# Issuing the sliding-attention block loads from GpSimd's queue instead of SyncE's

### What does this kernel compute?

```python
def project(x, norm_g, w_in, q_norm_g, k_norm_g):
    z = rms_norm(x, norm_g) @ w_in              # 1024 -> 3328 columns
    ...
    win_q = rms_norm(p[4].reshape(B, T, WIN_HEADS, HEAD_DIM), q_norm_g)
    win_k = rms_norm(p[5].reshape(B, T, WIN_KV_HEADS, HEAD_DIM), k_norm_g)
    win_v = p[6].reshape(B, T, WIN_KV_HEADS, HEAD_DIM)

def sink_attention(q, k, v, keep, dist, slopes, sink):
    s = jnp.einsum('bnqhgd,bnkhd->bnhgqk', q, k).astype(jnp.float32) * (HEAD_DIM ** -0.5)
    s = s - slopes.reshape(WIN_KV_HEADS, WIN_GROUP)[:, :, None, None] * dist
    s = jnp.where(keep[None, :, None, None], s, -jnp.inf)
    sk = sink.astype(jnp.float32).reshape(WIN_KV_HEADS, WIN_GROUP)[:, :, None, None]
    m = jnp.maximum(jnp.max(s, axis=-1, keepdims=True), sk)
    p = jnp.exp(s - m)
    p = p / (jnp.sum(p, axis=-1, keepdims=True) + jnp.exp(sk - m))
    return jnp.einsum('bnhgqk,bnkhd->bnqhgd', p.astype(v.dtype), v)
```

### What does the change do?

The two functions that load a block move, word for word but for the queue, from SyncE's program to GpSimd's. They are called at the same ticks as before. Within a tick the loads stand first in GpSimd's program, ahead of its subtractions, and the query and key loads now stand ahead of the value load, where in SyncE's program the output store and the value load came first. The stores and the other loads stay on SyncE.

```diff
     @block.sync
     def _(sp):
-        def load_block(b):
-            after(sp, scored, 2 * b)
-            cols = slice(merged(P * b), merged(P * b) + P)
-            for half, src in enumerate((s.norm_hi_q, s.norm_lo_q)):
-                r = slice(half * HD, (half + 1) * HD)
-                sp.dma_start(f32(qpart[r]), src[:, :, cols]).then_inc(block_in, 16)
...
-        def load_v_block(b):
...
             if x == ARRIVE:
                 seam.all_stored(sp)
-                load_block(0)
-                load_v_block(0)
...
             if st is not None:
                 store_o(st)
-                if st % 2 and st + 1 < STEPS:
-                    load_v_block((st + 1) // 2)
-            st = step_at(x, SOFTEN + 1)
-            if st is not None and st % 2 and st + 1 < STEPS:
-                load_block((st + 1) // 2)
...
     @block.gpsimd
     def _(pool):
+        def load_block(b):
+            after(pool, scored, 2 * b)
+            cols = slice(merged(P * b), merged(P * b) + P)
+            for half, src in enumerate((s.norm_hi_q, s.norm_lo_q)):
+                r = slice(half * HD, (half + 1) * HD)
+                pool.dma_start(f32(qpart[r]), src[:, :, cols]).then_inc(block_in, 16)
+            for half in range(2):
+                r = slice(half * HD, (half + 1) * HD)
+                pool.dma_start(f32(khi[r, :, b % 2, :]), s.norm_hi_k[:, :, cols]).then_inc(block_in, 16)
+                pool.dma_start(f32(klo[r, :, b % 2, :]), s.norm_lo_k[:, :, cols]).then_inc(block_in, 16)
+
+        def load_v_block(b):
+            after(pool, mixed, 4 * b)
+            i, j = divmod(b, QB)
+            pool.dma_start(f32(vwin[:, b % 2]).rearrange("p g c -> p (g c)"),
+                         s.win_v_parts[i, :, j * KV * P:(j + 1) * KV * P]).then_inc(v_block_in, 16)
+
         for x in range(END):
+            if x == ARRIVE:
+                seam.all_stored(pool)
+                load_block(0)
+                load_v_block(0)
+            st = step_at(x, SOFTEN + 1)
+            if st is not None and st % 2 and st + 1 < STEPS:
+                load_block((st + 1) // 2)
+            st = step_at(x, MIX1 + 1)
+            if st is not None and st % 2 and st + 1 < STEPS:
+                load_v_block((st + 1) // 2)
             n = ended(x, TURN_LAG)
```

### Where does the old version spend its time?

The page is one execution under the profiler, slowest core; times in us unless marked ns, Lnnn a source line. Parts: engine busy times, 40 slices in busy tenths (PEclk is TensorE's granted clock), DMA queues, the critical chain, the costliest instruction groups (busy, mean ns, idle before and its releaser), DMA issues.

```text
span 1488.0 us, 23500 instructions
## 1 busy us (share of the span) xinstructions
PE 1378.8 (93%) x7794; PEld 1167.1 (78%) x7794; DVE 1036.6 (70%) x1467; ACT 893.0 (60%) x1927; POOL 582.2 (39%) x481
## 2 busy tenths in 40 slices
PE   4999977999989999889998999999999999999988
PEld 3887766888878878779877998778888777777767
DVE  4666664667667676553678777888878988888931
ACT  5743333545545545343677777778777877777831
POOL 2020000200101101043656554776655776655742
PEclk9999998999999999979999999999999999999999
DMA  7125656554635546386788865765765654445633
GB/s 272 38 100 214 241 180 193 159 144 139 177 111 149 164 138 169 112 258 185 203 234 240 245 188 156 209 197 154 227 175 165 188 175 131 135 122 144 184 117 106
DMA packets 267534, 254.37 MB, mean 171 GB/s; under 512 B 22448, under 2 KB 198184, under 8 KB 266648
## 3 DMA queue, kind: packets, MB, share of 16 engines
q1 hardware_dynamic: 267416, 252.88, 57.2%
HBM read 165.84 MB, written 87.16 MB: 170 GB/s over the span
## 4 chain that ended last, share of the span: by engine, by line
PE 42%; issue 5%; POOL 3%; ACT 3%; DVE 2%; DMA 1%; SPq 0%; POOLq 0%; DVEq 0%; ACTq 0%
PE c_flow L2073 7%; PE c_flow L2074 7%; PE c_flow L2075 6%; PE c_turn L2040 6%; PE c_o L2053 4%; PE c_score L2028 4%; PE c_score L2029 3%; PE c_o L2054 3%; POOL c_weight L1852 2%; ACT cache_k_rows L1881 1%; PE c_flow L2088 1%; ACT f_keep L1878 1%; DMA gateT<-c_part 1%; PE c_score L2031 1%; ACT c_w_hi L1889 1%
## 5 line engine op out<-in xcount | busy, mean ns | idle before, releaser
L1852 POOL TENSOR_TENSOR c_weight<-cache_k_rows,f_kept 128x512 f32<-128x512 f32 (+2 forms) x320 | 306.2, 985 | 73.9 <-PE c_turn L2040 66.7
L1961 DVE TENSOR_TENSOR_SCAN f_kept<-f_keep,f_kept,c_score 128x513 f32<-128x513 f32 x192 | 245.1, 1277 | 38.7 <-ACT cache_k_rows L1881 31.1
L1359 POOL TENSOR_TENSOR f_w_lo<-f_w_raw,f_w_hi 128x1024 fp32r<-128x1024 f32 x64 | 153.5, 2399 | 252.8 <-ACT f_w_hi L1355 252.8
L1889 ACT ACTIVATE c_w_hi<-c_turn 128x512 fp32r<-128x512 f32 (+1 forms) x320 | 171.6, 537 | 104.0 <-PE c_turn L2040 100.7
L1969 DVE TENSOR_TENSOR c_w_lo<-c_turn,c_w_hi 128x512 fp32r<-128x512 f32 (+1 forms) x320 | 191.4, 598 | 56.2 <-ACT c_w_hi L1889 53.2
L1881 ACT ACTIVATE cache_k_rows<-c_score 128x512 f32<-128x512 f32 (+2 forms) x320 | 173.2, 541 | 38.2 <-POOL c_weight L1852 38.0
L104 PE MATMUL b_ps<-XH,w_w_hi 128*128 128x512 f32 (+1 forms) x480 | 178.7, 372 | 0.0
L76 POOL TENSOR_TENSOR w_w_lo<-w_w_raw,w_w_hi 128x1024 fp32r<-128x1024 f32 x18 | 43.4, 2410 | 345.2 <-ACT w_w_hi L71 345.2
L2040 PE MATMUL c_turn<-ident,c_weight 128*128 128x128 f32 x1088 | 172.7, 274 | 4.2 <-POOL c_weight L1852 3.2
L1878 ACT ACTIVATE f_keep<-c_score 128x512 f32<-128x512 f32 (+2 forms) x320 | 171.2, 535 | 7.4 <-PE c_score L2031 3.8
L106 PE MATMUL b_ps<-XH,w_w_lo 128*128 128x512 f32 (+1 forms) x480 | 169.8, 354 | 0.0
(11 more groups left out here) (238 smaller groups left out, 3140.9 us busy)
## 6 DMA issues: line engine op xcount, KB each, us to landing
f_k<-k_parts SPq DMA_DIRECT2D x80, 256.0 KB, 4.3
f_v<-v_parts SPq DMA_DIRECT2D x80, 256.0 KB, 2.7
f_w_raw<-in_w_in SPq DMA_DIRECT2D x32, 512.0 KB, 4.3
f_q<-q_parts SPq DMA_DIRECT2D x64, 256.0 KB, 5.3
f_w_raw<-in_w_out SPq DMA_DIRECT2D x32, 512.0 KB, 4.0
w_w_raw<-in_w_in SPq DMA_DIRECT2D x18, 512.0 KB, 4.7
k_parts<-b_part SPq DMA_DIRECT2D x16, 512.0 KB, 3.1
v_parts<-b_vpart SPq DMA_DIRECT2D x16, 512.0 KB, 3.4
```

Source lines behind the costliest of these rows:

```text
L1852: pool.tensor_tensor(weight[:, u.number % 2, j, 0:n], take[:, j, 0:n], kept[:, j, 1:n + 1], ALU.mult).then_inc(weighted, 1)
L1889: act.activation(w_hi[n][:, cols], turn_ps[c % 2][:, cols], ACT.Copy).then_inc(hi_ready, 1)
L1961: dve.tensor_tensor_scan(kept[:, j, down], keep[:, c % 2, down], score[c % 2][:, 0:1].to_broadcast([P, n]), above, ALU.mult, ALU.bypass).t ...
```

### What were the times without the change?

| | us |
|---|---|
| median time of 3 runs | 1496.17 |
| lowest, highest | 1492.26, 1497.48 |
| span of the profiled execution | 1488.0 |
| TensorE matmul busy | 1378.8 (93%) |
| VectorE busy | 1036.6 (70%) |
| ScalarE busy | 893.0 (60%) |
| GpSimd busy | 582.2 (39%) |
| DMA, share of 16 engines in hardware queue q1 | 57.2% |

### Did it help?

The kernel now needs 3.3% more time.

The changed kernel takes 1545.46 us, the median of 4 runs (1543.32 to 1548.86), against 1496.83 us for the kernel before (1492.26 to 1500.71): 48.6 us longer, a ratio of 1.0334 with a 95% interval of 1.0303 to 1.0365.

The account below looks back on a forecast made before the run. The prediction took TensorE as the bound; weighing a cheap GpSimd issue against late query and key loads (23 us, or 62 us) and some 5 us of held-up GpSimd work, it took +26 us: 1522 us, range 1489 to 1570.

Parts of the forecast that it names:

- The forecast of slower: Whole kernel: the change makes it slower, chance 0.65, against faster 0.18 and same 0.17.
- the 26 us of this forecast: Whole kernel: time added, taken by weighing a cheap issue on GpSimd against late query and key loads and held-up GpSimd work.
- TensorE in order sets the end of this part: From about 235 to 625 us: TensorE, busy 67.68 of 70.00 us, runs in order, so a late block stalls projection and attention.
- the price of an issue on GpSimd: Block loads: at 1.3 us an issue, 1.5 us late, 23 us over 15 blocks; queries at twice that, 62 us in all.
- the slack: Query and key loads: the sixth lands near 423.6, and the next scores want it near 424.
- 6.4 us in all: Waits on block loads before the change: 3.9 us before the score matmuls and 2.5 us before the value matmuls.
- The prediction's 5 us: GpSimd's 16 value subtracts and weight splits stand behind the issues, the row buffers behind them: some 5 us more.
- The rival of the prediction: GpSimd issues as fast as SyncE, loads start 1.9 us earlier, stores leave sooner, waits go: 1490 us; chance of faster 0.18.

### Why the direction was right and the reason was not

The kernel became 48.6 us slower because the change also turned the order of a tick: the load of the current block's values, once the first of seven, became the last. Its matmul wants it about 5.5 us after that block's scores, and TensorE runs in order, so it waited 42.1 us for that load where it had waited 1.1. Two runs show it from both sides. With the value load put first again, and all seven loads still on GpSimd, the kernel took 1492.01 us against 1496.69 before the change. With all loads left on SyncE and only the value load put behind the six others it took 1534.25 us.

Point by point:

- The forecast of slower, and the range of 1489 to 1570 us, held; the likeliest time, 1522 us, stood for half of the loss. Since the price that made the 26 us of this forecast was not there (the third point), the right direction was luck.
- That TensorE in order sets the end of this part, so that a late block load stalls it, was right: with the value load behind two, four and six other loads on GpSimd its matmul waited 22.4, 31.8 and 42.1 us, and the kernel took 23.5, 32.6 and 48.6 us more than before. That these rows run so close is partly chance: other waits shrank and the clock fell, told below, and the two partly cancel.
- The step that failed is the price of an issue on GpSimd. The prediction took 1.3 us, up to twice that for the queries, and had the query and key loads land 1.5 to 4.1 us late in 15 blocks. GpSimd took 0.59 to 0.70 us, near SyncE's 0.60 to 0.64. The queries left a median of 0.3 us after the scores instead of 2.2 us, and their wait is seen at the first block alone.
- The load that did come late was the one for which the prediction had no term. The description of the change said that the values now stand behind the queries and keys, and the slack was reckoned for the queries and keys only: they are wanted one step later, the values about half a step later. The failed reading is to have asked when the sixth load lands and not the seventh.
- The waits on these loads before the change, which the prediction put at 6.4 us in all, were less: its rows count one wait at the weight load and again at the matmul, and the matmuls alone waited 1.7 and 1.1 us.
- The prediction's 5 us for GpSimd's value subtracts held up behind the issues do not show: 13 of 16 subtracts still found GpSimd idle for ScalarE, and they took 1294 ns as before (1300).
- The rival of the prediction, that GpSimd issues as fast as SyncE, the loads start 1.9 us earlier and the time falls to 1490 us, is what happened once the order was put back: 1492.01 us, 0.32% faster (interval 0.16% to 0.47%). Why it is faster is open. In one profiled execution of each, the part that the change touches took 411.3 us against 415.0, with TensorE standing still for 23.9 us against 29.7, but the rest of the program took 8 us longer, so the spans (1492.4 and 1488.0 us) do not show it.

The clock takes part in the loss. The part that the change touches, from the projection's first matmul to its last, grew by 47.9 us: 29.8 are TensorE standing still and 18.1 are the same matmuls running longer, 403.40 against 385.34 us. Behind the wait of 3.13 us that ended at 318.0 the windows of the changed kernel read (TensorE's busy time in the second place, its granted clock third from the end):

```profile
319.00:322.40 3.40, 3.40 (x11) 2.63 (x10) 2.16 (x5) 1.19 (x2) 0.00 (x0) 0.51 0.00 0
322.40:346.30 23.90, 19.10 (x121) 17.00 (x119) 14.47 (x29) 11.01 (x31) 6.63 (x8) 1.00 0.50 147
```

So the granted clock stood at the lower of its two levels, 1.2 GHz, and then at 2.4 GHz until beside the next block's wait. Between 260 and 670 us it fell 11 times like this, for 40.8 us in all, each time within 1.5 us of the end of a wait of 2.0 to 5.5 us before a value matmul, ten of them for the value load. In the kernel before it fell once between 260 and 620 us, for 3.4 us, beside such a wait of 5.1 us. A late load therefore cost twice: the wait, and slower matmuls around its end.

Of the 48.6 us, the order alone makes 37.6 on SyncE. The other 11.0 us belong to the last place on GpSimd's queue and are explained in part. The value waits are 4.8 us longer (42.1 against 37.3) and the first block's scores wait 3.1 us longer (4.6 against 1.5), but other waits are shorter, so that all standing still in the part is 4.4 us longer (59.5 against 55.1) and the matmuls run 3.3 us longer (403.40 against 400.12). The rest was not isolated.

### What carries over to other kernels?

When loads move to another queue, write down for each the moment at which its consumer wants it, and keep the order in which they are wanted; a tick in the program can serve two blocks with different deadlines. Price the last load of the new order, not the last of the old one, and measure how long it takes to land in its new place: behind other loads that was 4.2 to 5.0 us on GpSimd's queue and 2.6 us on SyncE's. Look at TensorE's granted clock around the waits as well: here a late load cost its wait and slower matmuls beside it. To tell a queue from an order, cross them: new queue with the old order, old queue with the new order.

### What did the runs show of the hardware?

An issue from GpSimd's program cost about what one from SyncE's did, 0.59 to 0.70 us against 0.60 to 0.64 (medians by load), and the value load issued first landed in 2.7 us from GpSimd and 2.5 us from SyncE. The Trainium skill, "DMA: Bandwidth & Descriptors", Specifications, gives a first-byte latency of about 1 us on the GpSimd path and about 0.6 us from SyncE. The trace, which shows landing and not the first byte, has 0.2 us between them, less than that difference.

On GpSimd's queue a load of 128 KB right behind two of 256 KB took 5.0 us to land instead of 2.7; as the last of seven it took 4.2 us there and 2.6 us on SyncE. That the bytes ahead in GpSimd's queue hold it is one reading and was not isolated; the same six loads ahead of it on SyncE made no such delay, and stores of the output and of the projection were in flight in every run.

The same 14.69 MB went in far fewer packets. The rows of DMA queues (packets, MB, share of 16 engines) of the kernel after:

```profile
q1 hardware_dynamic: 239000, 238.19, 50.4%
q0 software_dynamic: 5376, 14.69, 4.0%
```

Before, queue q1 had all 252.88 MB in 267416 packets. So the moved loads took 28416 packets of 517 bytes on average there, and 5376 here, which are 3584 of 4096 bytes and 1792 of 4 bytes. The Trainium skill, "DMA: Bandwidth & Descriptors", SWDGE vs HWDGE vs iDMA, says that a packet of the software path holds up to 64 descriptors and preferably no more than 4096 bytes; the 4096 bytes agree with that.

The first block's loads were slow on GpSimd's queue: its six query and key loads took 7.5 to 8.3 us to land in the changed kernel, and 3.3 to 4.4 us on SyncE before. A store of keys in flight beside them also took longer (10.3 us against 7.3), so whether this is the queue's first use or traffic stays open.
